# Prompt attention: scaling the probabilities inside the transposing matmul, through diagonal matrices

## The edit

The exponentials are no longer scaled. VectorE multiplies the identity with the row factors into eight 128x128 diagonal matrices (four query tiles, two head groups), in one instruction, into one of two buffers. A matmul of each block of exponentials with the diagonal matrix of its query tile takes the place of the transpose, and its result is the transposed, scaled block. The scaling on ScalarE is gone; the compressed units are as before.

```diff
+        diagonal0 = sb("row_factors", [P, 8 * P])
+        diagonals = [a.rearrange("p (g i t) -> p g i t", g=2, i=4) for a in (diagonal0[:], free[:, 1280:1280 + 8 * P])]
...
-            def scale(n):
-                if units[n][1] != CMP:
-                    b = big(n) % 2
-                    act.wait_ge(rs_ready, big(n) + 1)
-                    for g in range(2):
-                        pr = prob[b][g][:, P_AT[3]:P_AT[3] + 512]
-                        m = nc.scalar.activation(pr, pr, ACT.Copy, scale=rs[:, b, g, 3:4])
-                    m.then_inc(a_scaled, 1)
...
                 v(nc.vector.reciprocal(rs[:, b], rs[:, b]))
                 nc.vector.tensor_tensor(rs[:, b], rs[:, b], gates(r, br), ALU.mult).then_inc(rs_ready, 1)
                 dve.wait_ge(rs_ready, big(n) + 1)
-                for g in range(2):
-                    for i in range(3):
-                        pr = prob[b][g][:, P_AT[i]:P_AT[i] + P * (i + 1)]
-                        m = nc.vector.tensor_scalar(pr, pr, rs[:, b, g, i:i + 1], None, ALU.mult)
-                m.then_inc(scaled, 1)
+                if big(n) >= 2:
+                    same = n - 2 if units[n - 2][1] != CMP else n - 3
+                    dve.wait_ge(t_done, steps(same + 1))
+                nc.vector.tensor_tensor(diagonals[b], k.ident[:].unsqueeze(1).unsqueeze(1).to_broadcast([P, 2, 4, P]),
+                                        rs[:, b].unsqueeze(3).to_broadcast([P, 2, 4, P]), ALU.mult).then_inc(diagonal_made, 1)
...
-                    pe.wait_ge(scaled, n + 1)
-                    if br != CMP:
-                        pe.wait_ge(a_scaled, big(n) + 1)
+                    if br == CMP:
+                        pe.wait_ge(scaled, n - big(n) + 1)
+                    else:
+                        pe.wait_ge(diagonal_made, big(n) + 1)
...
                         for i in range(j, 4):
-                            mm = nc.tensor.transpose(t_ps[:, bank, at + P * (i - j):at + P * (i - j) + P],
-                                                     prob[big(n) % 2][g][:, P_AT[i] + P * j:P_AT[i] + P * j + P], k.ident[:])
+                            mm = nc.tensor.matmul(t_ps[:, bank, at + P * (i - j):at + P * (i - j) + P],
+                                                  prob[big(n) % 2][g][:, P_AT[i] + P * j:P_AT[i] + P * j + P],
+                                                  diagonals[big(n) % 2][:, g, i], start=True, stop=True)
```

More of the change, by code:

```diff
@@ L1033, in prompt_attention_stage @@
         o_ps = ctx.enter_context(nc.psum_tensor("pa_o", [P, 512], F32))
-        ld, s_done, mx_ready, e_done, rs_ready, scaled, a_scaled, t_done, t_copied, t_cdve, pv_done, o_free, vch = (sem(n) for n in (
-            "pa_ld", "pa_sd", "pa_mx", "pa_e", "pa_rs", "pa_sc", "pa_asc", "pa_td", "pa_tc", "pa_tcd", "pa_pv", "pa_of", "pa_v"))
+        ld, s_done, mx_ready, e_done, rs_ready, scaled, diagonal_made, t_done, t_copied, t_cdve, pv_done, o_free, vch = (sem(n) for n in (
+            "pa_ld", "pa_sd", "pa_mx", "pa_e", "pa_rs", "pa_sc", "pa_diag", "pa_td", "pa_tc", "pa_tcd", "pa_pv", "pa_of", "pa_v"))
         units = [(r, br) for r in range(REP) for br in (CMP, SEL, WIN)]
@@ L1112, in _ @@
                     exponentials(n, 2)
-                    scale(n)
                 if n and units[n - 1][1] != CMP:
```

## The computation

```python
def masked_softmax(s, mask):
    s = jnp.where(mask, s.astype(jnp.float32), NEG)
    p = jax.nn.softmax(s, axis=-1)
    return jnp.where(mask, p, 0.0)
...
    o_cmp = jnp.einsum('bqgrc,bcgd->bqgrd', p_cmp, vc.astype(f32))
...
    o_sel = jnp.einsum('bqgrk,bqgkd->bqgrd', masked_softmax(s, smask), v_sel)
...
    o_win = jnp.einsum('bqgrk,bkgd->bqgrd', masked_softmax(s, wmask), vw.astype(f32))
    g = gates.reshape(bsz, nq, 3, N_KV, GQA_REP)[..., None]
    o = g[:, :, 0] * o_cmp + g[:, :, 1] * o_sel + g[:, :, 2] * o_win
```

## Baseline

| | before |
|---|---|
| time, median of 3 runs | 2297.99 us (2294.0 to 2302.68) |
| profiled execution | 2307.28 us, its span 2305.6 us |
| mean granted TensorE clock | 0.957 |
| TensorE busy | 2138.7 us, 93% |
| VectorE busy | 1658.9 us, 72% |
| ScalarE busy | 819.5 us, 36% |

### Profiler output for the unedited kernel

One profiled execution on the slowest core, in us unless ns is written; L12 is line 12 of the kernel. 1 busy time (PEld: TensorE's weight loads), 2 busy tenths in 40 slices (PEclk: granted clock), 3 DMA queues, 4 the chain that ended last, 5 costly groups with the idle time before them and its releaser, 6 DMA issues. The chain is left out here.

```text
span 2305.6 us, 36410 instructions
## 1 busy us (share of the span) xinstructions
PE 2138.7 (93%) x11485; PEld 1867.4 (81%) x11485; DVE 1658.9 (72%) x3758; ACT 819.5 (36%) x1552; POOL 739.1 (32%) x653
## 2 busy tenths in 40 slices
PE   7986998876799899998998999999999999999989
PEld 5545886543699899987997889988999999999878
DVE  6556313655564597997997777778989898888853
ACT  2131213542432234337885333333333232323231
POOL 0521230202233354454553222224333333343203
PEclk9998898778899999999999999999999999999999
DMA  5205543405322334437777777788878787887711
GB/s 219 26 26 122 167 144 129 138 20 164 106 83 92 108 132 140 145 127 253 226 208 264 276 296 301 307 308 294 317 269 301 279 294 291 282 297 272 265 48 42
DMA packets 194281, 448.23 MB, mean 194 GB/s; under 512 B 26433, under 2 KB 109634, under 8 KB 184642
## 3 DMA queue, kind: packets, MB, share of 16 engines
q1 hardware_dynamic: 137314, 222.02, 29.5%
q0 software_dynamic: 44288, 156.92, 19.7%
q10 hardware_dynamic: 12576, 67.97, 7.7%
HBM read 394.07 MB, written 54.80 MB: 195 GB/s over the span
## 5 line engine op out<-in xcount | busy, mean ns | idle before, releaser
L2836 PE MATMUL e_ps<-w_hi,v_hi 128*128 128x448 f32 x512 | 190.5, 372 | 13.5 <-DVE w_lo L2704 9.6
L1659 PE MATMUL e_ps<-x_hi,u_hi 128*128 128x448 f32 x512 | 189.1, 369 | 5.4 <-DVE u_lo L2634 5.4
L2525 ACT ACTIVATE v_hi<-v_raw 128x512 fp32r<-128x512 f32 x256 | 158.4, 624 | 97.8 <-PE e_ps L2848 49.1
L2848 PE MATMUL e_ps<-w_hi,v_hi 128*128 128x448 f32 x512 | 189.0, 369 | 3.3 <-issue 3.3
L2848 PE MATMUL e_ps<-w_hi,v_lo 128*128 128x448 f32 x512 | 189.0, 369 | 0.0
L2848 PE MATMUL e_ps<-w_lo,v_hi 128*128 128x448 f32 x512 | 189.0, 369 | 0.0
L1659 PE MATMUL e_ps<-x_lo,u_hi 128*128 128x448 f32 x512 | 188.9, 369 | 0.0
L1659 PE MATMUL e_ps<-x_hi,u_lo 128*128 128x448 f32 x512 | 188.9, 369 | 0.0
L2836 PE MATMUL e_ps<-w_lo,v_hi 128*128 128x448 f32 x512 | 188.8, 369 | 0.0
L2836 PE MATMUL e_ps<-w_hi,v_lo 128*128 128x448 f32 x512 | 188.8, 369 | 0.0
L2033 POOL TENSOR_TENSOR r_u_lo<-r_u_raw,r_u_hi 128x1024 fp32r<-128x1024 f32 x50 | 132.1, 2644 | 147.4 <-ACT r_u_hi L1980 147.4
(11 more groups left out here) (577 smaller groups left out, 5614.1 us busy)
## 6 DMA issues: line engine op xcount, KB each, us to landing
v_raw<-in_v_tab ACTq DMA_DIRECT2D x62, 1024.0 KB, 7.3
u_raw<-in_u_tab SPq DMA_DIRECT2D x64, 512.0 KB, 5.4
mixT<-gate_scr SPq DMA_DIRECT2D x32, 896.0 KB, 5.9
gate_scr<-gate_stage SPq DMA_DIRECT2D x13, 2048.0 KB, 8.8
r_u_raw<-in_u_tab SPq DMA_DIRECT2D x50, 512.0 KB, 3.8
gelu_scr<-mixT SPq DMA_DIRECT2D x32, 448.0 KB, 2.7
acts_and_rows<-gelu_scr SPq DMA_DIRECT2D x16, 896.0 KB, 7.8
m_w_raw<-in_w_mix SPq DMA_DIRECT2D x24, 512.0 KB, 3.5
```

What stands on the lines that cost most here:

```text
L1659: mm = pe.matmul(out, as_r(u), as_r(x[:, i, 0:TD]), start=(i == 0 and n == 0), stop=(i == KD - 1 and n == 2))
L2525: nc.scalar.activation(as_r(v_hi[:, c % 4]), v_raw[:, c // 4, c % 4], ACT.Copy).then_inc(v_hi_made, 1)
L2836: mm = nc.tensor.matmul(ps[:, c, 0:TD], as_r(v[:, c % 4, e]), as_r(w[b][:, e]), start=(first and e == 0 and n == 0), stop=(last and e == E ...
L2848: mm = nc.tensor.matmul(ps[:, 4 + c % 4, 0:TD], as_r(v[:, c % 4, e]), as_r(w[b][:, e]), start=(e == 0 and n == 0), stop=(e == EG - 1 and n ...
```

## Measured

The edit hardly moved the run time (+0.32%).

The changed kernel takes 2303.48 us (median of 20 runs, 2299.4 to 2314.32) and the kernel before 2296.64 us in the same session (2292.27 to 2308.86): a ratio of 1.0032, with a 95% interval of 1.0019 to 1.0045. That is 0.3% slower, about 7 us.

What follows compares the result with a forecast made beforehand. No engine was taken as full in prompt attention; rounds alternate between softmax and unbroken TensorE work. Four rounds at 3 us, about 12, less a few for faster clocks, gave about 9 us: 2307 us, between 2293 and 2321.

Steps and rivals of the forecast that it cites:

- The sum by which 9 us was reached: Prompt attention: 3 us a round over four rounds, about 12 us, less a few for faster clocks in scores and values.
- about 2.6 us for a group of them: TensorE in prompt attention: ten transposes of 1.31 us become twenty instructions of about 2.6 us.
- The saving on VectorE: Per large unit, one product of 1.2 us replaces scalings of 1.75 us; about 0.55 us helps once a round.
- 3 us a round: Prompt attention: longer transpose groups in TensorE's unbroken run add about 3.5 us, less 0.55 us saved on VectorE.
- the few taken off for faster scores and values: Prompt attention: faster clocks in score and value products lower about 12 us over four rounds to about 9 us.
- The strongest way to the other side: Added matmuls keep TensorE at 2.4 GHz throughout; 3 to 4 us a round returns, near 2290 us; faster given 0.1.
- the removed scaling on ScalarE: Two ScalarE scalings of 512 columns per large unit, said to run beside the VectorE scalings.

## Afterwards

### Why the prediction was right, and where its sum was not

The prediction was 2307 us, 9 us slower, and the kernel became about 7 us slower (ratio 1.0032, interval 1.0019 to 1.0045). The direction and the cause hold. The sum by which 9 us was reached does not hold in its parts, and that it came so near the time is partly luck: prompt attention, for which it was made, lost only 2.85 us in the traces.

**The main cause: TensorE does each block in two f32 instructions where it did one transpose.** With the transposes put back and all else of the change kept (the row factors are then left out), the kernel took 2297.31 us, 0.9983 of the kernel before instead of 1.0032, and prompt attention fell from 120.80 to 114.51 us. In the kernel before, with each transpose written as an f32 matmul with the identity and nothing else altered, prompt attention rose from 117.95 to 123.81 us. So the matmuls cost 5.9 to 6.3 us of this stage. That a block needs two instructions was right (20 for 10 in a group), and so was about 2.6 us for a group of them at full clock (2.50 measured). The Trainium skill has a rule that points the same way: "Perfetto Trace Analysis", section "Transposes", asks that logical transposes be written as transposes, not as standard matmuls. The traces agree: here a block took 131 ns as a transpose and 250 ns as an f32 matmul, both at full clock.

**The saving on VectorE: right in size for the step, but the rest of the change gives more.** One product of 1,024 elements was estimated at 1.2 us in place of 1.75 us; it took 1.22 us. That 0.55 us was taken to help once in each of four rounds, 2.2 us in all. From one round's window scores to their last part, the stretch in which this step lies on the path, the changed kernel was 0.53, 0.22 and 0.44 us quicker in the second to fourth rounds and not in the first, 1.2 us in all. The two comparisons nevertheless give 3.0 and 3.4 us for everything but the matmuls. In the kernel with the transposes back, the last two rounds are shorter by 1.7 and 1.1 us. Of the 1.7 us, 1.4 us are the value products of one unit, which took 2.60 us for 4.04 because the clock was back up sooner (0.90 granted over these products for 0.57).

**The step that failed: "3 us a round" from three of the four groups of transposes in a round, those in the unbroken run of TensorE work.** I priced them at 3.5 us a round (the terms named there add up to 3.9) and took off 0.55 us for VectorE. Measured with that saving in it, the four rounds came out at -0.8, -0.1, +0.3 and +3.5 us. The matmuls by themselves cost 5.9 to 6.3 us over all rounds, where the price was 14 us, or about 11 after the few taken off for faster scores and values. The denser work kept or regained 2.4 GHz sooner than I assumed: in the second round all groups of 20 took 2.5 us, two of them in place of tens that took 2.4 us at the low clock, and the compressed scores took 1.08 us for 1.92. The traced loss sits in the last round (29.85 us for 26.35), where two groups of 20 ran wholly or partly at the low clock, in 4.63 and 4.04 us.

The strongest way to the other side, a clock that stays up throughout, was thus half true, and an experiment made it almost wholly true: with eight extra matmuls in two waits a round the changed kernel ran every group after the first round's first at 2.5 us, its stage took 116.34 us, and the whole kernel 0.998 of the kernel before (0.9962 to 0.9998). With its own waits filled by eleven, the kernel before had a stage of 116.09 us and 0.9982 of its time (0.9964 to 1.0001). So with the waits filled the change is worth nothing that these runs can tell, not the 10 us that I then expected between the two. What pays for the second instructions there is the removed scaling on ScalarE. The prediction put it at nothing, since it ran beside the scaling on VectorE. In the kernel before with its waits filled, it held the copy out of the transposed tile back until 1.3 us after the transposes had ended (442.31 for 441.04 us), and the next group waited 1.46 us for that copy. In the kernel as it was, where the clock was low, the same group did not wait. This is read from the rows; no run took that scaling out alone.

The Trainium skill, "TensorE: Matmul & The Clock Gate", section "Part 4: PE-mode transpose", states that transposes do not count as work for the clock as matmuls do. The traces fit it: in the first two rounds the same two groups ran at full clock as matmuls (2.50 and 2.47 us for 20) and at the low clock as transposes (2.40 and 2.39 us for 10). No run kept the work equal and exchanged only the mode, so it is not shown. Nor is the clock kept out by the mode alone: ten transposes also ran in 1.31 us at a granted clock of 1.00, behind value products.

**What stays open.** The traced stage lost 2.85 us, twice, to within 0.03 us. The timed runs lost about 7 us (interval 4.4 to 10.3, from the ratio), and 1.0057 of the time in a second session. About 4 us are therefore not found in any trace. One candidate is the pace of TensorE in the later expert stage. What is left of the span without prompt attention is 2176.0 to 2178.5 us in the five traces at the quicker pace and 2187.7 to 2188.8 us in the three at the slower one. Both traces of the kernel before are at the slower pace and both of the changed kernel at the quicker one, so two medians can also differ by how many executions ran at which. How many did was not recorded, and whether the change alters it was not tried.

### What to carry to other kernels

Folding a scale into a transpose replaces one transpose by an f32 matmul of two instructions, so it pays only where TensorE would wait anyway; here a saving of 0.5 us on VectorE per large unit was paid for with 1.2 us more TensorE work, at full clock, in each of two groups. Before adding up durations in a stage with waits, look at which level of the clock each group runs, and price a denser stream at the level it will bring about. A change in the work of one engine can be split into its two halves by two kernels, one for each half, and a stage measured from one landmark to another separates them where whole times of 2300 us do not.

### What the runs showed of the hardware

- The falls of the granted clock follow the order of the work closely: in two executions of the changed kernel the 16 groups repeat to within 0.02 us, low ones included (4.63 and 4.63, 4.04 and 4.03 us).
- A few added instructions can make a kernel shorter: eight f32 matmuls of 128 columns in two waits of each round, about 2 us of work, took 4.5 us off a stage of 120.8 us. The stage behind it gave 1.6 us of that back.
- At a granted clock of 1.00 and no gap TensorE still has two paces in the expert stage: 2421 recorded matmuls in 500 us in both traces of the kernel before and with the transposes back, 2469 in those of the changed kernel and the other three. The stage is some 10 us shorter at the quicker pace (991.7 us for 1002.6). What sets it was not tried.
